# Dilated attention: score products on 64 rows per head, spread over two PSUM tensors, in place of a zero-doubled q

## The chip, the cores and the metric

One NeuronCore of a Trainium2 chip runs the whole two-layer encoder. The metric is the device time of one execution in microseconds (us), as the median of several runs. A profile of one further execution, taken by the hardware profiler, is read beside it. TensorE shows as PE (matmuls) and PEld (weight loads), VectorE as DVE, ScalarE as ACT, GpSimd as POOL, and SyncE, which issues the DMAs, as SP.

## The reference

The model is a trunk of two layers on 512 + 256 tokens of width 1024. Layer 0 has two mixers side by side; the change is in the first, a dilated windowed attention ("mixer A"), which is this, cut to what matters:

```python
for g, (window, dilation) in enumerate(((128, 1), (512, 4), (2048, 16))):   # three head groups of 4 heads
    s = einsum('brnqhd,brnkhd->brnhqk', qb, kband) * 64 ** -0.5             # scores, head size 64
    s = where(valid, s + bias, NEG_INF)                                     # bias by distance
    m = max(s); p = exp(s - m); den = sum(p)
    o = einsum('brnhqk,brnkhd->brnqhd', p / den, vband)
    lse = m + log(den)
...
out = sum over g of softmax(lse over g)[g] * o[g]
```

Everything is float32. The rest of the model (the second mixer, the projections, two expert layers, the neighbourhood attention of layer 1) is not touched.

## The kernel before, in words

The kernel is written out by hand for each engine, with counting semaphores; `run` goes through eight phases, and between two phases all five engines wait for each other (`arrive`, `all_arrived`). Mixer A is phase "a". For each of its three head groups it projects v, q and k from the normed tokens (`Project`, `MixerA.blocks`, 12 blocks of 24 matmuls, then 4 blocks that transpose v), and then runs the attention of that group (`Attention`). Projection blocks land alternately in the two banks of `proj_ps`; ACT copies the even ones out, DVE the odd ones (`copies`, L893).

q is stored zero-doubled: `self.q` has one plane of 128 rows per head, of which the head's own 64 rows hold q times the scale and the other 64 rows are zero. POOL zeroes it once (`pool_zero`, L856), ACT and DVE wait for that at L1023 and L1050, and each q block is copied out in two pieces of 64 rows (L897 to L903). k keeps two heads per plane of 128 rows, so that a score product takes all 128 rows, and the zeros remove the other head.

The attention works on units (`units_a`). A unit is one tile of queries, some heads, and the key tiles near by. Group 0 has 16 units: units 2 to 9 have one head each and 384 keys, the others two heads and 256 keys. Groups 1 and 2 have eight units each with all four heads: four units of 128 queries by 128 keys, then four of 64 by 64.

`Attention.pe` (L420) is a software pipeline over units. In step j TensorE makes the scores of unit j (L428, into bank j % 2 of `score_ps`), the transposes of the probabilities of unit j-2 (L439, into `pT_ps`) and the products with v of unit j-3 (L451, into `o_ps`). Step j's scores wait until the bias step of unit j-2 has read its bank (L426, semaphore `negated`). DVE (`dve`, L464) adds the bias to the scores of unit j and takes the maximum in one pass over PSUM (L484, then `negated`); it waits for the scores and for the transposes of unit j-2, and copies the results of unit j-3 out (L982 to L984). ACT (`act`, L517) copies the transposes of unit j-2 out (L525) and takes the exponentials of unit j, one per head (L533).

Two things run beside the attention of groups 0 and 1. Half way through the units, ACT and DVE split a weight slab of the next group in two parts (`middle`: L844 on ACT, then L849 on DVE, each over 128 x 2048 elements). After the last unit, in steps n to n+3, TensorE makes the first four projection blocks of the next group (`beside`), and the remaining ones follow. Before the attention of group 2 comes the projection of the next mixer's latents (`mix_b.latent_pe`), and ACT and DVE compute its norms before they turn to the attention.

`settle` is a semaphore increment on an engine's own queue that carries a wait in front of narrow matmuls. In the trace one float32 matmul of the code shows as two MATMUL records. A tile is written as rows x columns of the weights: 128\*128 is the whole array, 128\*64 half of its columns, 64\*64 a quarter.

The lines of the bookkeeping that the steps below use:

```python
pe.wait_ge(self.negated if self.bias else self.exped, after(u0 + j - 2))
for i, h in enumerate(u.heads):
    last = pe.matmul(score_ps[:u.nq, j % 2, u.cols(i)], q(u, h), k(u, h), start=True, stop=True)
last.then_inc(self.scored, 1)
```

Of the kernel before, what the change touches and what calls it, by code (L numbers as in the profile page):

```python
# [28 lines left out]
NT = TOK // P  # L29
# [5 lines left out]
AH = 4  # L35
# [31 lines left out]
def after(n):  # L67

    return n + 3
# [87 lines left out]
def program(nc, x_in, gains, w_a, w_qb, w_kvb, w_out, w_c, t5, onehot, rpb, router, w_gate, w_up, w_down,  # L157
            final_g, ident_in, col_mask, q_table, rope_in, token_numbers, y_out):
    es = ExitStack()
    with es:  # L160
# [237 lines left out]
        class Attention:  # L398
# [6 lines left out]
            def __init__(self, name, carve, bias):  # L405
# [11 lines left out]
                self.o_turned = slots(f"{name}_o_turned")  # L417
                self.o_in = slots(f"{name}_o_in")

            def pe(self, pe, units, u0, t0, q, k, v, o_sb, beside=None):  # L420
                n, tile = len(units), 0
                for j in range(n + 4):
                    if j < n:
                        u = units[j]

                        pe.wait_ge(self.negated if self.bias else self.exped, after(u0 + j - 2))  # L426
                        for i, h in enumerate(u.heads):
                            last = pe.matmul(score_ps[:u.nq, j % 2, u.cols(i)], q(u, h), k(u, h), start=True, stop=True)  # L428
                        last.then_inc(self.scored, 1)
                    elif beside:  # L430
                        beside(j - n)
                    if 2 <= j <= n + 1:
                        u, b = units[j - 2], j % 2
                        pe.wait_ge(self.exped, after(u0 + j - 2))
                        pe.wait_ge(self.pT_in, after(u0 + j - 4))
                        if u.kt < P:
                            settle(pe)
                        for i in range(len(u.heads) * len(u.tiles)):
                            last = pe.transpose(pT_ps[:u.kt, b, i * u.nq:(i + 1) * u.nq],  # L439
                                                self.probs[:u.nq, b, i * u.kt:(i + 1) * u.kt], ident[:u.nq, :u.nq])  # L440
                        last.then_inc(self.turned, 1)
                    if 3 <= j <= n + 2:
                        u, b = units[j - 3], (j - 3) % 2
                        pe.wait_ge(self.pT_in, after(u0 + j - 3))
                        pe.wait_ge(self.o_out, after(u0 + j - 4))
                        if u.kt < P:
                            settle(pe)
                        for i, h in enumerate(u.heads):
                            for m, t in enumerate(u.tiles):
                                at = (i * len(u.tiles) + m) * u.nq  # L450
                                last = pe.matmul(o_ps[:u.nq, 0, i * HD:(i + 1) * HD],  # L451
                                                 self.pT[:u.kt, b, at:at + u.nq], v(u, h, t),
                                                 start=(m == 0), stop=(m == len(u.tiles) - 1))
                        last.then_inc(self.summed, 1)
                    if o_sb is not None and j >= 4 and units[j - 4].last:
                        u, b = units[j - 4], tile % 2
                        pe.wait_ge(self.o_out, after(u0 + j - 4))
                        pe.wait_ge(self.o_in, after(t0 + tile - 1))
                        if u.nq < P:
                            settle(pe)  # L460
                        pe.transpose(o_ps[:, 1, :u.nq], o_sb[:u.nq, b], ident[:u.nq, :u.nq]).then_inc(self.o_turned, 1)
                        tile += 1

            def dve(self, dve, units, u0, t0, bias, out, turned_out, beside=None, middle=None):  # L464
                n, tile, done = len(units), 0, 0
                for j in range(n + 4):
                    if middle and j == n // 2 + 1:
                        middle()
                    if j < n:
                        u, b = units[j], j % 2  # L470
                        dve.wait_ge(self.scored, after(u0 + j))
                        if self.bias:
                            dve.wait_ge(self.turned, after(u0 + j - 2))
                            settle(dve)
                            for i, h in enumerate(u.heads):
                                bb = bias(u, h)
                                shape = "p (b r c) -> p b r c" if len(bb.shape) == 4 else None
                                s, o = score_ps[:u.nq, b, u.cols(i)], self.probs[:u.nq, b, u.cols(i)]
                                if shape:
                                    dims = dict(b=bb.shape[1], r=bb.shape[2])  # L480
                                    s, o = s.rearrange(shape, **dims), o.rearrange(shape, **dims)
                                elif len(bb.shape) == 3:
                                    s, o = (y.rearrange("p (b c) -> p b c", b=bb.shape[1]) for y in (s, o))
                                last = dve.tensor_tensor_reduce(o, s, bb, -1.0, HIGH, ALU.add, ALU.min, nmax[:u.nq, j, i:i + 1])  # L484
# [285 lines left out]
        class MixerA:  # L770
# [3 lines left out]
            def __init__(self):  # L774
# [7 lines left out]
                c = Carve(C_PARTS_AT + DC * TOK + SLOTS * DC * SLAB)  # L782
                self.onehot = c(1024)
                assert c.at <= ARENA - 8 * D
                self.q = c(AH, TOK)
                self.vT = c(2, TOK)
                self.bias = [c(AH, 384), c(AH, P), c(AH, P)]
                self.att = Attention("a", c, bias=True)
# [7 lines left out]
                self.t4 = j(NT, AH)  # L796
                assert j.at <= ARENA - DC * D
                self.proj = Project("a")
                self.zeroed = sem("a_zeroed")
                self.tabled = sem("a_tabled")  # L800
                self.mask_set = sem("a_mask_set")
                self.f_ready = sem("a_f_ready")
# [50 lines left out]
                pool.tensor_copy(a_hi[:, 0], self.raw(0)).then_inc(self.slab_hi, 1)  # L853
                self.split_lo(pool, 0)

            def pool_zero(self, pool):  # L856
                pool.memset(self.q, 0.0).then_inc(self.zeroed, 1)

            def blocks(self, g):
                out = []  # L860
                for p in range(3):
# [31 lines left out]
            def copies(self, g):  # L893
                parts = ((0, PROMPT), (PROMPT, SAMPLE))
                out = [self.spread(self.vT[:, pair], g, s, n) for pair in (0, 1) for s, n in parts]

                def heads(pair, s, n):  # L897
                    def copy(eng, bank):
                        for h in range(2):
                            last = self.spread(self.q[:, 2 * pair + h], g, s, n, slice(h * HD, (h + 1) * HD), self.scale)(eng, bank)  # L900
                        return last
                    return copy
                out += [heads(pair, s, n) for pair in (0, 1) for s, n in parts]  # L903
                out += [self.spread(self.k[:, pair], g, s, n) for pair in (0, 1) for s, n in parts]
                for ts in self.v_blocks(g):
                    rows = P if g == 0 or ts[0] < 4 else HD
# [4 lines left out]
                return A_BLOCKS // 2 * g  # L911

            def q_of(self, g):
                return lambda u, h: run_a(self.q[:, h], g, u.tile)

            def k_of(self, g):
                def k(u, h):
                    ap = self.k[:, h // 2]
                    if g == 0:
                        return ap[:, u.tiles[0] * P:(u.tiles[-1] + 1) * P]  # L920
                    return run_a(ap, g, u.tile)
                return k
# [69 lines left out]
            def pe(self, pe):  # L992
# [8 lines left out]
                for g in range(GROUPS):  # L1001
# [2 lines left out]
                    more = g + 1 < GROUPS  # L1004
                    if not more:
                        mix_b.latent_pe(pe)
                    self.att.pe(pe, self.units[g], self.u0[g], self.t0[g], self.q_of(g), self.k_of(g), v, None,
                                (lambda d: self.pe_block(pe, g + 1, d)) if more else None)
                    if more:
# [10 lines left out]
            def act(self, act):  # L1020
                self.split_hi(act, 1)
                self.split_hi(act, 2)
                act.wait_ge(self.zeroed, 1)  # L1023
                self.act_proj(act, 0)
                for g in range(GROUPS):
                    if g + 1 < GROUPS:
# [17 lines left out]
            def dve(self, dve):  # L1044
# [2 lines left out]
                    dve.tensor_copy(self.f[0:12, b * 512:(b + 1) * 512], score_ps[0:12, b, :]).then_inc(self.f_out, 1)  # L1047
                self.split_lo(dve, 1)
                self.split_lo(dve, 2)
                dve.wait_ge(self.zeroed, 1)  # L1050
                self.dve_proj(dve, 0)
                dve.wait_ge(self.bias_in, 16 * GROUPS * (P // CB))
                for g in range(GROUPS):
# [1467 lines left out]

        @block.gpsimd
        def _(pool):
            run(pool, {"mix0": [mix_a.pool_first], "a": [mix_a.pool_zero, mix_b.latent_pool], "b": [mix_a.merge_pool],
                       "moe0": [experts.pool(0), mix_c.pool_early], "c": [mix_c.pool],
                       "moe1": [experts.pool(1)]},
                {"mid0": [mids[0].pool], "moe0": [tails[0].pool_lo], "mid1": [mids[1].pool]})
# [101 lines left out]
```

## Time and profile before

| | us |
|---|---|
| median of 3 runs | 2350.06 |
| lowest, highest | 2348.45, 2350.55 |
| the profiled execution | 2351.68 |
| its span, first to last instruction | 2349.9 |
| PE busy in it | 2172.6 (92% of the span) |
| DVE, ACT, POOL busy in it | 1508.3, 1293.0, 294.0 |

The profiled execution's own time is 1.78 us over its span and 1.62 us over the median of the runs. Starts in the timeline are counted from the span's start. A timeline line merges like instructions that follow each other: start, busy time, engine, line, operation, tile out<-in, shape of the weights, shape of the result, and how many; in brackets stands the idle time before it and what ended it. Matmuls overlap, so that the time from one line's start to the next one's start (a step, below) is what TensorE spent, and the busy time is a little longer.

### The profile page before, as it was taken

Reading aid. Unit: us, or ns where it says so; the run is one execution under the profiler, and the core shown is the slowest. Engines: PE = TensorE matmul, PEld = TensorE weight load, DVE = VectorE, ACT = ScalarE, POOL = GpSimd, SP = SyncE. Lnnn points to the kernel's source line nnn. Section 1 sums busy time; section 2 is a strip of 40 time slices with the busy share of each in tenths; the row PEclk is TensorE's granted clock in tenths of the full one; section 3 lists DMA queues with packets and bytes.
Section 4 is the critical chain, followed back from the end, with each engine's and each line's share of the span. In section 5 each row is a group of like instructions: output and inputs, shape, how many; then the busy total and the mean of one; then the engine's idle time right before and its main releaser. Section 6 shows DMA issues by size and latency. Waiting matters only on the chain. (4 is left out here: it accounts for less than half of the span.)

```text
span 2349.9 us, 32682 instructions
## 1 busy us (share of the span) xinstructions
PE 2172.6 (92%) x11688; PEld 1652.9 (70%) x11688; DVE 1508.3 (64%) x2073; ACT 1293.0 (55%) x1629; POOL 294.0 (13%) x242
## 2 busy tenths in 40 slices
PE   4998999998969999999996999999969999999997
PEld 3787886666846777777764988887756777777774
DVE  4223124556378898898885345444477889889886
ACT  4234143445246777777775334344436777767774
POOL 1000023000001122112203010010000221221210
PEclk9998998999979999999997999999979999999998
DMA  3301104000179999999982111111149999999993
GB/s 133 88 30 48 57 11 157 23 12 1 76 288 395 390 383 383 391 388 383 386 302 103 42 50 42 42 31 73 45 184 400 387 388 391 384 387 391 384 390 138
DMA packets 139604, 503.89 MB, mean 214 GB/s; under 512 B 14935, under 2 KB 23511, under 8 KB 136196
## 3 DMA queue, kind: packets, MB, share of 16 engines
q1 hardware_dynamic: 132292, 477.39, 52.8%
q0 software_dynamic: 6944, 24.38, 4.5%
q8 instruction: 50, 0.82, 0.1%
q10 hardware_dynamic: 288, 1.05, 0.1%
q14 instruction: 30, 0.25, 0.0%
HBM read 472.77 MB, written 31.52 MB: 215 GB/s over the span
## 5 line engine op out<-in xcount | busy, mean ns | idle before, releaser
L2051 DVE TENSOR_TENSOR w_lo<-arena,w_hi_more 128x2048 fp32r<-128x2048 f32 x192 | 431.3, 2286 | 121.5 <-ACT w_hi_more L2047 121.5
L2051 DVE TENSOR_TENSOR w_lo<-arena,w_hi 128x2048 fp32r<-128x2048 f32 x192 | 433.0, 2284 | 22.3 <-ACT w_hi L2047 19.7
L2047 ACT ACTIVATE w_hi<-arena 128x2048 fp32r<-128x2048 f32 x192 | 356.0, 1905 | 21.6 <-PE proj_ps L2065 12.6
L2047 ACT ACTIVATE w_hi_more<-arena 128x2048 fp32r<-128x2048 f32 x192 | 356.4, 1903 | 3.7 <-DMA arena<-w_up 3.3
L750 ACT ACTIVATE arena<-proj_ps 128x512 f32<-128x512 f32 (+6 forms) x78 | 40.1, 514 | 237.7 <-PE proj_ps L736 224.3
L2065 PE MATMUL proj_ps<-w_lo,x_hi 128*96 128x512 f32 x512 | 161.6, 397 | 0.0
L2065 PE MATMUL pT_ps<-w_lo,h_hi 128*96 128x512 f32 x512 | 161.1, 396 | 0.0
L2065 PE MATMUL score_ps<-w_lo,x_hi 128*96 128x512 f32 x512 | 159.7, 393 | 0.0
L661 ACT ACTIVATE arena<-pT_ps 128x512 f32<-128x512 f32 (+3 forms) x140 | 74.9, 535 | 146.1 <-PE pT_ps L596 145.5
L752 DVE COPY arena<-proj_ps 128x256 f32<-128x256 f32 (+6 forms) x44 | 22.5, 511 | 171.5 <-PE proj_ps L736 169.2
L2065 PE MATMUL proj_ps<-w_hi_more,x_lo 128*96 128x512 f32 x368 | 114.9, 393 | 0.0
L2065 PE MATMUL score_ps<-w_hi,x_lo 128*96 128x512 f32 x368 | 114.8, 393 | 0.0
L2065 PE MATMUL score_ps<-w_hi,x_hi 128*96 128x512 f32 x368 | 114.7, 392 | 0.0
L2065 PE MATMUL proj_ps<-w_hi_more,x_hi 128*96 128x512 f32 x368 | 114.6, 392 | 0.0
L2065 PEld LDWEIGHTS proj_ps<-w_lo,x_hi 128*96 128x96 f32 x512 | 83.9, 164 | 36.5 <-issue 0.3
L2065 PEld LDWEIGHTS pT_ps<-w_lo,h_hi 128*96 128x96 f32 x512 | 83.5, 163 | 36.3
L2065 PEld LDWEIGHTS score_ps<-w_lo,x_hi 128*96 128x96 f32 x512 | 82.6, 161 | 35.7
L2268 POOL COPY moe_scatter_idx<-idxT 96x1 uint32 (+1 forms) x30 | 5.5, 182 | 812.5 <-ACT arena L2144 812.5
L736 PE MATMUL proj_ps<-n_hi,c_qk_hi 128*128 128x384 f32 x256 | 102.2, 399 | 3.8 <-POOL n_lo L336 3.8
L583 PE MATMUL score_ps<-arena 128*128 128x256 f32 (+4 forms) x328 | 98.8, 410 | 7.1 <-DVE arena L752 4.8
L736 PE MATMUL proj_ps<-n_hi,a_hi 128*128 128x256 f32 (+1 forms) x288 | 99.5, 346 | 0.0
L736 PE MATMUL proj_ps<-n_lo,a_hi 128*128 128x256 f32 (+1 forms) x288 | 98.3, 341 | 0.0
(249 smaller groups left out, 4830.8 us busy)
## 6 DMA issues: line engine op xcount, KB each, us to landing
arena<-w_gate SPq DMA_DIRECT2D x128, 1024.0 KB, 8.5
arena<-w_up SPq DMA_DIRECT2D x128, 1024.0 KB, 8.2
arena<-w_down SPq DMA_DIRECT2D x128, 1024.0 KB, 6.7
aT<-w_a SPq DMA_DIRECT2D x12, 1024.0 KB, 4.9
arena<-w_c SPq DMA_DIRECT2D x12, 1024.0 KB, 4.8
arena<-w_out SPq DMA_DIRECT2D x2, 4096.0 KB, 16.3
residual_rows<-x SPq DMA_DIRECT2D x12, 512.0 KB, 2.6
arena<-residual_rows SPq DMA_DIRECT2D x6, 1024.0 KB, 7.3
```

Of the source, the lines that this page charges most:

```text
L583: last = pe.matmul(score_ps[:u.nq, j % 2, u.cols(i)], q, keys, start=(k == 0), stop=(k == len(passes) - 1))
L661: act.activation(self.pT[:u.kt, (j - 2) % 4, :w], pT_ps[:u.kt, b, :w], ACT.Copy).then_inc(self.pT_in, 1)
L736: last = pe.matmul(out(bank), a, b, start=(c == 0 and k == 0), stop=(c == n - 1 and k == 2))
L750: return eng.activation(dst, src(bank), ACT.Copy, scale=1.0 if scale is None else scale)
L752: return eng.tensor_copy(dst, src(bank))
L2047: act.activation(self.hi(run, i), self.raw[:, slot], ACT.Copy).then_inc(self.w_hi, 1)
L2051: dve.tensor_tensor(self.lo(run, i), self.raw[:, self.raw_slot(run, i)], self.hi(run, i).bitcast(F32), ALU.subtract).then_inc(self.w_lo, 1)
L2065: last = pe.matmul(bank[:CAP, half], a[:, c], w[:, j, half * 512:(half + 1) * 512], start=(c == 0 and n == 0), stop=(c == DC - 1 and n == 2))
L2268: pool.tensor_copy(self.scatter_idx[:CAP, :], idxT[:CAP, bass.ds(e, 1)]).then_inc(self.relisted, 1)
```

## The change

q becomes `c(2, TOK)`, laid out as k is, two heads to a plane of 128 rows; there are no zeros, no `pool_zero`, no waits for it, and one copy per q block. A score product takes the 64 rows of its own head from q and from k: rows 0 to 63 for heads 0 and 2, rows 64 to 127 for heads 1 and 3. The scores of even heads go to bank 0 and those of odd heads to bank 1 of one PSUM tensor, and the tensors alternate between `score_ps` and `proj_ps` (`scores_of`). Scores are issued by batches that begin with an even head (`begins`): in group 0 the one-head units 2 to 9 go two at a time, every other unit is a batch of its own. A batch waits until the bias step has read the batch before the last one (`read_before`), and the wait goes through `settle`. Since `proj_ps` now holds scores, the first projection block beside the last units waits for the bias step of the last unit, and in group 2 TensorE waits until the latents are copied out (`all_out`) before the first scores.

```diff
+            def begins(self, units, j):
+                return units[j].heads[0] % 2 == 0
+            def batch(self, units, j):
+                return sum(self.begins(units, i) for i in range(j + 1)) - 1
+            def read_before(self, units, j):
+                firsts = [i for i in range(len(units)) if self.begins(units, i)]
+                b = self.batch(units, j)
+                return firsts[b - 1] - 1 if b >= 2 else -1
+            def scores_of(self, units, j, h):
+                u = units[j]
+                at = h // 2 * u.nk if len(u.heads) == 4 else 0
+                return (score_ps, proj_ps)[self.batch(units, j) % 2][:u.nq, h % 2, at:at + u.nk]
+            def pe_scores(self, pe, units, u0, j, q, k):
+                if not self.begins(units, j):
+                    return
+                pe.wait_ge(self.negated, after(u0 + self.read_before(units, j)))
+                settle(pe)
+                ends = [i for i in range(j + 1, len(units)) if self.begins(units, i)] + [len(units)]
+                for i in range(j, ends[0]):
+                    for h in units[i].heads:
+                        last = pe.matmul(self.scores_of(units, i, h), q(units[i], h), k(units[i], h), start=True, stop=True)
+                    last.then_inc(self.scored, 1)
             def pe(self, pe, units, u0, t0, q, k, v, o_sb, beside=None):
                     if j < n:
-                        u = units[j]
-
-                        pe.wait_ge(self.negated if self.bias else self.exped, after(u0 + j - 2))
-                        for i, h in enumerate(u.heads):
-                            last = pe.matmul(score_ps[:u.nq, j % 2, u.cols(i)], q(u, h), k(u, h), start=True, stop=True)
-                        last.then_inc(self.scored, 1)
+                        self.pe_scores(pe, units, u0, j, q, k)
                     elif beside:
+                        if j == n:
+                            pe.wait_ge(self.negated, after(u0 + n - 1))
                         beside(j - n)
...
                                 shape = "p (b r c) -> p b r c" if len(bb.shape) == 4 else None
-                                s, o = score_ps[:u.nq, b, u.cols(i)], self.probs[:u.nq, b, u.cols(i)]
+                                s, o = self.scores_of(units, j, h), self.probs[:u.nq, b, u.cols(i)]
                                 if shape:
...
                 assert c.at <= ARENA - 8 * D
-                self.q = c(AH, TOK)
+                self.q = c(2, TOK)
                 self.vT = c(2, TOK)
...
                 self.proj = Project("a")
-                self.zeroed = sem("a_zeroed")
                 self.tabled = sem("a_tabled")
...
-            def pool_zero(self, pool):
-                pool.memset(self.q, 0.0).then_inc(self.zeroed, 1)
-
             def blocks(self, g):
...
-                def heads(pair, s, n):
-                    def copy(eng, bank):
-                        for h in range(2):
-                            last = self.spread(self.q[:, 2 * pair + h], g, s, n, slice(h * HD, (h + 1) * HD), self.scale)(eng, bank)
-                        return last
-                    return copy
-                out += [heads(pair, s, n) for pair in (0, 1) for s, n in parts]
+                out += [self.spread(self.q[:, pair], g, s, n, scale=self.scale) for pair in (0, 1) for s, n in parts]
                 out += [self.spread(self.k[:, pair], g, s, n) for pair in (0, 1) for s, n in parts]
...
             def q_of(self, g):
-                return lambda u, h: run_a(self.q[:, h], g, u.tile)
+                return lambda u, h: run_a(self.q[h % 2 * HD:(h % 2 + 1) * HD, h // 2], g, u.tile)
                 def k(u, h):
-                    ap = self.k[:, h // 2]
+                    ap = self.k[h % 2 * HD:(h % 2 + 1) * HD, h // 2]
                     if g == 0:
...
                         mix_b.latent_pe(pe)
+                        mix_b.lat.all_out(pe, NT)
                     self.att.pe(pe, self.units[g], self.u0[g], self.t0[g], self.q_of(g), self.k_of(g), v, None,
...
                 self.split_hi(act, 2)
-                act.wait_ge(self.zeroed, 1)
                 self.act_proj(act, 0)
...
                 self.split_lo(dve, 2)
-                dve.wait_ge(self.zeroed, 1)
                 self.dve_proj(dve, 0)
...
         def _(pool):
-            run(pool, {"mix0": [mix_a.pool_first], "a": [mix_a.pool_zero, mix_b.latent_pool], "b": [mix_a.merge_pool],
+            run(pool, {"mix0": [mix_a.pool_first], "a": [mix_b.latent_pool], "b": [mix_a.merge_pool],
                        "moe0": [experts.pool(0), mix_c.pool_early], "c": [mix_c.pool],
```

## Rows read from the trace of the kernel before

**Rows 1.** Windows: busy time of each engine in seven stretches; PEclk 1.00 is full speed.

```profile
core 0: us, PE busy (x) PEld busy (x) DVE busy (x) ACT busy (x) POOL busy (x), PEclk, DMA share, GB/s
103.90:110.80 6.90, 4.56 (x10) 3.42 (x11) 3.45 (x9) 2.09 (x5) 0.00 (x0) 0.51 0.10 43
110.80:124.90 14.10, 14.10 (x94) 11.22 (x92) 6.05 (x34) 11.11 (x27) 0.00 (x0) 1.00 0.06 19
124.90:128.00 3.10, 0.20 (x2) 0.00 (x0) 3.09 (x7) 0.64 (x2) 0.00 (x0) 0.98 0.00 0
128.00:134.70 6.70, 6.62 (x23) 5.84 (x24) 2.09 (x14) 3.36 (x12) 0.00 (x0) 0.50 0.01 2
134.70:142.40 7.70, 7.70 (x60) 7.19 (x58) 3.81 (x24) 5.60 (x16) 0.00 (x0) 1.00 0.10 35
206.40:214.60 8.20, 8.16 (x79) 7.39 (x77) 3.57 (x30) 8.20 (x36) 0.00 (x0) 1.00 0.11 36
214.60:219.10 4.50, 0.05 (x1) 0.00 (x0) 3.43 (x15) 2.05 (x5) 0.00 (x0) 0.72 0.00 0
```

**Rows 2.** Timeline, PE, first head group: start us, busy us, line, tile, shape, count.

```profile
106.24 4.85 PE L428 MATMUL score_ps<-arena 128*128 128x256 f32 x10 [3.39 <-DVE arena L752]
110.93 0.60 PE L439 MATMUL pT_ps<-ident,arena 128*128 128x128 f32 x4
...
117.11 0.86 PE L428 MATMUL score_ps<-arena 128*128 128x384 f32 x2
117.81 0.49 PE L439 MATMUL pT_ps<-ident,arena 128*128 128x128 f32 x3
...
129.38 2.02 PE L428 MATMUL score_ps<-arena 128*128 128x256 f32 x4
131.20 0.85 PE L439 MATMUL pT_ps<-ident,arena 128*128 128x128 f32 x3
...
138.00 1.08 PE L428 MATMUL score_ps<-arena 128*128 128x256 f32 x4
138.92 0.60 PE L439 MATMUL pT_ps<-ident,arena 128*128 128x128 f32 x4
...
142.37 0.48 PE L736 MATMUL proj_ps<-n_hi,a_hi 128*128 128x512 f32 x1
```

**Rows 3.** Timeline, PE, the next mixer: products into halves of the output rows (L608).

```profile
390.55 0.60 PE L596 MATMUL pT_ps<-ident,arena 128*128 128x128 f32 x4
390.99 1.02 PE L583 MATMUL score_ps<-arena 128*128 128x512 f32 x2
...
396.37 0.60 PE L596 MATMUL pT_ps<-ident,arena 128*128 128x128 f32 x4
396.90 1.09 PE L608 MATMUL o_ps<-arena 128*64 128x128 f32 x16
397.93 1.12 PE L583 MATMUL score_ps<-arena 128*128 128x512 f32 x2
```

**Rows 4.** Timeline, single lines of POOL, ACT and DVE around the first group.

```profile
44.41 2.66 POOL L857 MEMSET arena<- 128x3072 f32 x1 [18.31 <-DVEq L272]
...
55.98 0.60 ACT L750 ACTIVATE arena<-proj_ps 128x512 f32<-128x512 f32 x1 [7.88 <-PE proj_ps L736]
...
108.47 0.42 DVE L484 CUSTOM_DVE_ANT_0 arena<-score_ps,arena 128x256 f32<-128x256 f32 x1 [2.48 <-issue]
...
122.98 1.89 ACT L844 ACTIVATE a_hi<-aT 128x2048 fp32r<-128x2048 f32 x1
...
142.59 0.09 DVE L484 DVE_READ_ACCUMULATOR2_ANT nmax<- 128x1 f32 x1
```

**Rows 5.** Timeline, second head group: PE and DVE at its opening, PE late in it.

```profile
202.13 4.54 PE L428 MATMUL score_ps<-arena 128*128 128x128 f32 x24 [3.31 <-issue]
...
203.66 0.29 DVE L484 CUSTOM_DVE_ANT_0 arena<-score_ps,arena 128x128 f32<-128x128 f32 x1 [1.63 <-PE score_ps L428]
...
221.02 1.12 PE L428 MATMUL score_ps<-arena 128*64 128x64 f32 x8
```

**Rows 6.** Timeline, third head group: PE near its opening, ACT near its end.

```profile
335.43 0.88 PE L428 MATMUL score_ps<-arena 128*128 128x128 f32 x5 [2.06 <-DVE nmax L484]
...
349.08 0.35 ACT L533 ACTIVATE arena<-arena,nmax 64x64 f32<-64x64 f32 x1 [0.37 <-DVE nmax L484]
```

## The prediction, made before the changed kernel was run

> **What bounds the kernel now.** I read the windows first, stage by stage, then the timeline of TensorE, and then the lines of the other engines at the places where TensorE waits. The change touches the attention of the three head groups only, so the question is in which of these stretches the scores stand on the path.
>
> In group 0 TensorE is the bound: from 110.8 to 124.9 it is busy all 14.10 us, while DVE works 6.05 and ACT 11.11 [rows 1]. Before that, it runs at the lower clock level, 1.2 GHz (0.51); it had been idle for 3.39 us until DVE's last copy [rows 1, 2]. In the middle ACT starts its slab split at 122.98 [rows 4], DVE's half follows, and TensorE does 0.20 us of work in 3.10 [rows 1]. After that it is the bound again, first at 0.50 of the clock for 6.7 us, then at full clock [rows 1].
>
> In group 1 it is different: from 206.4 to 214.6 ACT is busy 8.20 of 8.20 us, with the exponentials and copies of four heads per unit [rows 1]. There faster scores bring nothing. Only the opening (ACT waits for DVE, DVE for the first scores) and the stretch after the second split, which holds TensorE up for 4.50 us [rows 1], hang on them. In group 2 TensorE waits 2.06 us for DVE near the opening, and ACT waits 0.37 us near the end [rows 6].
>
> **What goes for nothing.** The zeroing is 2.66 us on POOL at 44.41, and ACT's first copy of a projection starts at 55.98 after 7.88 us idle [rows 4]: the wait for the zeros was long met. Without that cover it would be worth those 2.66 us. The halved q copies lie behind projection blocks in the same way, since ACT waits for TensorE there; uncovered, each would be worth one copy, 0.60 us [rows 4]. The new wait for the latents in group 2 holds back scores that afterwards wait 2.06 us for DVE [rows 6]; a copy like that of 0.60 us fits in there. Behind it on TensorE's queue stand only those scores.
>
> **The price of a score step.** A one-head unit of 384 keys takes 117.81 - 117.11 = 0.70 us, a two-head unit of 256 keys 0.92 at full clock and 1.82 at the low one [rows 2]. If the two halves of the rows work side by side, two heads take the time of one. No row shows a product on rows 64 to 127. The nearest is L608, where two heads go to two halves of the columns: 16 matmuls of 128 columns in 397.93 - 396.90 = 1.03 us, 0.064 each, against 0.11 for a transpose of 128 columns (four in 390.99 - 390.55 = 0.44) [rows 3]. So halves do run in parallel. The bounds are none of a step saved, or half; I take half.
>
> **The price of a changed tile.** In front of L608 the same four transposes take 0.53 instead of 0.44, and the first product behind it is busy 1.12 instead of 1.02 [rows 3]: 0.09 on the way in, 0.10 on the way out. In its 1.03 us, 16 times 0.055 (half of 0.11) leave 0.15 more, which may belong to it as well. So a batch pays 0.19 to 0.35 for its two changes; I take 0.30, and 0.40 at the low clock, since part of it doubles there. `settle` itself I take for free: it stands in front of narrow matmuls already.
>
> **Group 0, the opening.** Up to the first transposes, 8 matmuls of 256 columns and 2 of 384 take 110.93 - 106.24 = 4.69 us, 1.67 ns per column [rows 2]. Unit 0 has 1024 columns, 1.71 us; half of it is 0.85, so DVE begins that much before 108.47 [rows 4]. Units 0 and 1 then end near 108.0 (106.24 + 2 times 0.85). The batch of units 2 and 3 (1536 columns, halved 1.28) starts when DVE has done unit 0, two passes of 0.42 after 107.62, so near 108.5, and ends near 109.8; the transposes start near 110.0 instead of 110.93, 0.9 earlier, but at the low clock (0.4 lost). Up to ACT's split, before has the steps of units 3 to 8, six times 0.70; after has three batches of 0.70 + 0.30, which is 1.2 less. Together 1.7; some of it is lost to ACT and DVE, which are short of time in the opening: I take 1.5, and it passes whole through the split, for the split follows the units.
>
> **Group 0, behind the split.** Unit 10 is hidden by the stall. Units 11 and 12 run at the low clock: 0.91 - 0.40 = 0.5 each. With 1.0 us less work at the low clock, as much of what follows falls into it, and costs 0.5 back. Units 13 to 15 save 0.46 - 0.30 = 0.16 each, 0.5 together. New is the wait for the last bias step: it ends at 142.68 [rows 4] where the first projection block began at 142.37 [rows 2]; 0.4 lost. What queues behind it is the whole projection of group 1. Sum of group 0: 1.5 + 1.0 - 0.5 + 0.5 - 0.4 = 2.1 us.
>
> **Groups 1 and 2.** In the opening of group 1 DVE starts 1.53 us after the first score [rows 5]; its eight matmuls of 128 columns are most of that, half saved is 0.6 (0 to 0.75). Behind the split, unit 7 is 8 matmuls busy for 1.12 [rows 5], already in a narrow tile, so no change is added: 0.5. The wait for its last bias step falls under the products with v. Group 2: at most ACT's 0.37, I take 0.3. Sum: 1.4 us.
>
> **The sum** is 2.1 + 1.4 = 3.5 us. The profiled execution took 2351.68, 1.62 above the median of the runs, and would take 2348.2; from the median, 2346.5. That is 0.15%, and about 0.2% (4.7 us) is what a measurement of this kernel can tell from no change.
>
> **The rivals.**
>
> *A, the low clock stays away.* If TensorE, with another rhythm of work, didn't fall to 1.2 GHz behind the first split, 6.62 us of work at 0.50 would take 3.3 less [rows 1], and units 11 and 12 would save 0.16 each in place of their net 0.5: 3.5 + 3.3 - 0.2 = 6.6, 2343.5. Against it: the stall grows by some 0.6 us, and the second one, of 4.50, fell too. For it: the first stall, of 3.10, was the shorter one, and the work in front of it changes.
>
> *B, the low clock stays longer.* The stall before it is longer, and the narrow matmuls behind it are shorter. Half of 6.7 us more at the low level would cost 1.7: 1.8 saved, 2348.3.
>
> *C, the halves overlap in order only.* Each product is two matmuls in a row on the same rows. If a matmul never passes an earlier one, the second of one head runs beside the first of the next, and four take the time of three, eight of five. Two heads then save a quarter of a step: opening 0.1 (at the low clock the first transposes start no earlier), the cold units 0.45 - 0.40, the warm ones 0.23 - 0.30, the wait -0.4, so group 0 loses 0.4; group 1 gains 0.9, group 2 0.2. Sum 0.7: 2349.4. L608 cannot tell: in such an order its 16 matmuls take nine slots of 0.11, 0.99 in all, and 1.03 was measured [rows 3]. The Trainium skill (TensorE: Matmul & The Clock Gate, Part 3: Packing small matmuls) states this rule: matmuls are in program order at start and at end. By that rule the sum is that of C. The step of L608 agrees with it as well as with full overlap.
>
> *D, the halves don't overlap.* Then only the changes of tile are left: three batches in the opening 0.9, two cold units 0.8, three warm ones 0.9, the wait 0.4, in the groups 1 and 2 about nothing: 3.0 slower, 2353.0. It decides as soon as a two-head step saves less than the 0.30 that it pays, a third of its 0.92. For it: nothing shows row halves in parallel; against it: column halves do.
>
> **How the numbers follow.** The forecast has 0.50, A 0.12, B 0.08, C 0.15, D 0.15. The predicted time is the forecast's, 2346.5. Its own range is 2343.5 to 2349, from the price of a change (0.19 to 0.35, about 1 us either way over the batches that count), the opening of group 1 and where the clock level moves. With the rivals the range is 2342.8 to 2353.2: below lies a part of A, above a part of D whose changes cost more. Faster by over 0.2% are A and two fifths of the forecast: 0.32. Slower by over 0.2% is D with changes at the upper price and a longer low clock, and a little of B: 0.10. The remaining 0.58 is within 0.2%.
>
> **What would show it.** Right: in the timeline a pair of 384-key heads takes about 0.70, the transposes behind it start 0.1 to 0.2 later than in a line without a change; TensorE's wait at the first split grows; ACT stays full in group 1. Wrong: a pair that takes 1.4 (D) or 1.05 (C); another clock behind the splits (A, B); a wait of over 0.5 us in front of the projection of group 1 or 2; a slower opening of group 0 because the batch of units 2 and 3 delays the first transposes.

## The result, and the profile after

The changed kernel takes 2366.29 us (median of 7 runs, 2363.16 to 2372.97), the kernel before, run beside it, 2350.55: a ratio of 1.007, 95% interval 1.005 to 1.0089. It is slower by 15.7 us and lies outside the range.

The profiled execution is the slowest of the seven (2372.97, span 2371.0). Their mean granted clocks go from 0.944 to 0.952, and the time falls as the clock rises; the kernel before has 0.960. So I read the windows first, for the clock. Each stretch goes from a group's first scores to the first product of what follows. The three of the kernel before:

```profile
106.20:142.30 36.10, 33.08 (x184) 27.58 (x184) 16.30 (x84) 21.75 (x59) 0.00 (x0) 0.84 0.04 15
202.10:223.60 21.50, 16.93 (x128) 15.72 (x128) 10.57 (x77) 14.86 (x64) 0.00 (x0) 0.76 0.08 26
331.40:356.70 25.30, 18.07 (x162) 16.08 (x160) 12.55 (x92) 18.86 (x80) 15.62 (x20) 0.86 0.11 33
```

The same of the kernel after (columns as in [rows 1]):

```profile
core 0: us, PE busy (x) PEld busy (x) DVE busy (x) ACT busy (x) POOL busy (x), PEclk, DMA share, GB/s
106.80:154.60 47.80, 45.98 (x184) 34.45 (x185) 17.32 (x85) 22.26 (x60) 0.00 (x0) 0.50 0.03 12
215.10:237.50 22.40, 19.95 (x128) 17.50 (x128) 10.58 (x77) 15.19 (x64) 0.00 (x0) 0.50 0.08 25
346.40:376.80 30.40, 23.00 (x160) 19.81 (x160) 11.42 (x91) 19.07 (x77) 15.58 (x20) 0.57 0.09 28
```

Group 0 is 11.7 us longer, group 1 0.9, group 2 with the step into the next mixer 5.1: 17.7 of the 21.1 by which the spans differ. The other 3.4 lie in the start (0.6), in the two projections behind groups 0 and 1 (0.7 and 1.1) and behind the last stretch (1.0). DVE and ACT have about as much to do as before (in group 0 17.32 and 22.26 us against 16.30 and 21.75). What differs is the clock: in groups 0 and 1 it never leaves 1.2 GHz, though TensorE is busy 45.98 of 47.80 us; before, it came back at 110.8 and 134.7 [rows 1].

TensorE's timeline in group 0, which answers to [rows 2]:

```profile
106.86 1.22 PE L449 MATMUL score_ps<-arena 64*128 64x256 f32 x4 [3.34 <-issue]
107.85 1.09 PE L449 MATMUL proj_ps<-arena 64*128 64x256 f32 x4
109.42 1.65 PE L449 MATMUL score_ps<-arena 64*128 64x384 f32 x4 [0.48 <-DVE nmax L513]
111.00 1.97 PE L468 MATMUL pT_ps<-ident,arena 128*128 128x128 f32 x8
...
135.44 1.51 PE L480 MATMUL o_ps<-arena 128*128 128x64 f32 x6 [1.28 <-DVE arena L1003]
136.89 1.23 PE L449 MATMUL proj_ps<-arena 64*128 64x256 f32 x4
138.04 0.90 PE L468 MATMUL pT_ps<-ident,arena 128*128 128x128 f32 x3
...
154.65 0.77 PE L765 MATMUL proj_ps<-n_hi,a_hi 128*128 128x512 f32 x1
```

The two halves of the rows do run side by side: two heads of 256 keys take 138.04 - 136.89 = 1.15 us, against 1.82 at the same clock before [rows 2]. The wait at the split has shrunk to 1.28, only because TensorE arrives late. So the scores became cheaper in cycles, and all products of the group run at half the clock.

### The profile page after: what moved, and what is told of

The parts are those of the page before. It is cut to its first block and busy times, and to the rows that moved or that the text cites. A ratio compares the mean times of both kernels' runs of the same rounds, so it can differ in the third digit from the quotient of the medians.

```text
span 2371.0 us, 32695 instructions
## 1 busy us (share of the span) xinstructions
PE 2196.4 (93%) x11688; PEld 1668.0 (70%) x11688; DVE 1505.4 (63%) x2067; ACT 1290.2 (54%) x1623; POOL 291.2 (12%) x241
## 3 DMA queue, kind: packets, MB, share of 16 engines
q10 hardware_dynamic: 288, 1.05, 0.1%
## 5 line engine op out<-in xcount | busy, mean ns | idle before, releaser
L779 ACT ACTIVATE arena<-proj_ps 128x512 f32<-128x512 f32 (+5 forms) x72 | 36.5, 507 | 242.4 <-PE proj_ps L765 229.1
```

Of the source, the lines that this page charges most:

```text
L779: return eng.activation(dst, src(bank), ACT.Copy, scale=1.0 if scale is None else scale)
```

## The experiments

Two theories at first. R: score products on 64 rows don't bring the clock to 2.4 GHz, those on 128 rows do. O: the new order, banks and waits keep it down. Ratios are to the kernel before, run beside each; fences are windows or timelines with the columns of above.

**Full rows in the new order.** The zeroing and the copies of q by heads are as before the change, too.

```diff
-                self.q = c(2, TOK)
+                self.q = c(AH, TOK)
...
-                return lambda u, h: run_a(self.q[h % 2 * HD:(h % 2 + 1) * HD, h // 2], g, u.tile)
+                return lambda u, h: run_a(self.q[:, h], g, u.tile)
...
-                    ap = self.k[h % 2 * HD:(h % 2 + 1) * HD, h // 2]
+                    ap = self.k[:, h // 2]
```

> The kernel after, but with the four zero-doubled q planes again, so that every score product takes all 128 rows; batches, banks and waits are the new ones. Theory R (products on 64 rows leave TensorE at 1.2 GHz, products on 128 rows bring it to 2.4): the granted clock comes back some 5 us after the first scores of group 0, as in the kernel before, group 0's attention takes 35 to 37.5 us in place of 47.8, and the whole 2349 to 2354. Theory O (the new order, banks and waits keep the clock down): group 0 stays at 0.50 throughout; without the overlap its 7168 score columns cost 12 us more than in the kernel after, so 58 to 60 us, and the whole is over 2376.

2350.44 us, ratio 0.9991 (0.9979 to 1.0002). Windows of the three groups:

```profile
105.70:141.80 36.10, 31.79 (x184) 26.27 (x184) 16.85 (x87) 21.52 (x59) 0.00 (x0) 0.91 0.04 15
201.60:223.70 22.10, 17.14 (x128) 15.70 (x128) 10.57 (x77) 14.80 (x64) 0.00 (x0) 0.81 0.08 26
333.10:358.70 25.60, 19.62 (x160) 17.27 (x160) 12.36 (x91) 18.53 (x77) 15.62 (x20) 0.80 0.11 33
```

The clock comes back, group 0 takes the 36.10 us of before, and the whole time is that of before: O falls. On the whole time, order, banks and waits cost nothing that can be measured. Within group 0 they do cost something: the 36.10 us come about at a mean clock of 0.91 in place of 0.84. TensorE's timeline at full clock shows the price:

```profile
116.75 1.51 PE L449 MATMUL score_ps<-arena 128*128 128x384 f32 x4
...
119.04 0.50 PE L468 MATMUL pT_ps<-ident,arena 128*128 128x128 f32 x3
119.73 0.85 PE L480 MATMUL o_ps<-arena 128*128 128x64 f32 x6 [0.19 <-DVE arena L1013]
120.42 1.51 PE L449 MATMUL proj_ps<-arena 128*128 128x384 f32 x4
```

A pair of one-head units takes 120.42 - 116.75 = 3.67 us here, against 3.30 in the order of before (two times 1.65, as the kernel before with fill shows below). In the new order two products with v follow each other with only the short transposes between them, and the second waits for DVE.

**64 rows, not side by side.** This takes the overlap away and leaves the score products as long as before.

```diff
-run_a(self.q[h % 2 * HD:(h % 2 + 1) * HD, h // 2], g, u.tile)
+run_a(self.q[0:HD, h // 2], g, u.tile)
...
-                    ap = self.k[h % 2 * HD:(h % 2 + 1) * HD, h // 2]
+                    ap = self.k[0:HD, h // 2]
```

> The kernel after, but odd heads too take rows 0 to 63 (of q and k of their pair, so that their scores are those of the even heads): products on 64 rows that cannot run side by side, and take TensorE as long as those of the kernel before. Theory R (it is the 64 rows): the clock stays at 0.50 through group 0; its 7168 score columns take 23.9 us in place of about 12, group 0's attention 56 to 60 us, and the whole 2376 to 2390. Theory S (it is the shorter time of the score products, with TensorE waiting more in between): the clock comes back as in the kernel before, group 0 takes 35 to 38 us, the whole 2348 to 2354.

2386.35 us, ratio 1.0143 (1.0122 to 1.0163), as R had it. Group 0:

```profile
106.50:164.40 57.90, 57.44 (x184) 42.28 (x185) 17.41 (x85) 22.38 (x60) 0.00 (x0) 0.50 0.03 10
```

**Full rows for the first two tiles of each group.**

```diff
+                return a[:, h // 2] if u.tile < 2 else a[h % 2 * HD:(h % 2 + 1) * HD, h // 2]
```

> The kernel after, but the score products of the first two query tiles of each group take all 128 rows of q and k (both heads' products in one sum), and only the later ones 64. Theory R with a clock that products on 64 rows hold once it is up: it rises to 2.4 GHz some 5 us after the first scores of group 0, holds up to ACT's slab split, and stays low behind it up to the projection; group 0 takes 38 to 42 us, the whole 2353 to 2359. Theory R with a clock that falls back as soon as the products on 64 rows begin: up for some 3 to 8 us, group 0 44 to 48 us, the whole 2361 to 2367. Theory O: as the kernel after, low throughout, over 2366.

2359.63 us (nine runs from 2354.22 to 2368.09), ratio 1.0041 (1.0026 to 1.0057). Group 0 of the profiled run, the fastest, up to the split, a part of that, and behind the split:

```profile
110.00:126.80 16.80, 13.46 (x93) 9.97 (x91) 8.15 (x33) 10.77 (x26) 0.00 (x0) 1.00 0.05 16
116.56:124.40 7.84, 7.43 (x52) 5.22 (x51) 2.90 (x18) 5.43 (x12) 0.00 (x0) 1.00 0.09 32
126.80:146.90 20.10, 19.14 (x81) 15.32 (x82) 7.29 (x45) 9.62 (x29) 0.00 (x0) 0.50 0.04 14
```

The scores on 64 rows begin at 116.56. From there to 124.40 the clock that the full rows had brought up stays at 1.00; after the wait at the split, 64-row products don't bring it back in 19 us. The median lies just above the expected range, and the spread of the runs suggests that this doesn't always go so.

**Each score product twice.** The same halves side by side, for twice as long.

```diff
+                    for _ in range(2):
                         for h in units[i].heads:
                             last = pe.matmul(self.scores_of(units, i, h), ...
```

> The kernel after, with each unit's score products issued twice to the same place: still 64 rows, still side by side, but as much time of TensorE in scores as in the kernel before. Theory R: the clock stays at 0.50 in group 0, which takes 58 to 61 us (12 more), the whole 2378 to 2390. Theory S: the clock comes back, group 0 takes 35 to 38 us, the whole 2348 to 2354.

2355.05 us, ratio 1.0019 (1.0007 to 1.003). Here R falls in this form. Groups 0 and 1:

```profile
106.60:146.00 39.40, 35.40 (x232) 26.99 (x232) 16.81 (x86) 21.71 (x59) 0.00 (x0) 0.89 0.04 15
205.80:227.50 21.70, 17.29 (x192) 15.58 (x192) 10.57 (x77) 14.86 (x64) 0.00 (x0) 0.77 0.08 27
```

With twice the score work, group 0 takes 39.4 us in place of 47.8, because the clock comes back; group 0 and the whole are a little longer than the 35 to 38 and 2348 to 2354 that were expected for that case. So 64 rows as such don't hold it down. Two more runs ask what does: the amount of work (L), or half of the array lying idle (H).

**Full rows, half the columns.** Zero-doubled planes as in the first run; only the first half of each unit's keys is computed.

```diff
+                    pe.matmul(score_ps[:, b, :], ident[:], x[:, 0, 0:512], start=True, stop=True)
                     pe.matmul(score_ps[0:12, b, :], self.table[0:33, :], ...
...
+                        n = units[i].nk // 2
-                        last = pe.matmul(self.scores_of(units, i, h), q(units[i], h), k(units[i], h), ...
+                        last = pe.matmul(self.scores_of(units, i, h)[:, :n], q(units[i], h), k(units[i], h)[:, :n], ...
```

> New order with the zero-doubled planes (all 128 rows), but each score product computes the first half of its keys only (the other scores are left as they were in PSUM): as much work of the array as in the kernel after, on full rows. Theory L (the clock comes back only with as much work of the array in the score products as before, rows times columns, however it is laid out): 0.50 throughout group 0, its attention 46 to 50 us, the whole 2362 to 2372. Theory R (it is products on 64 rows that leave it low): the clock comes back, group 0 31 to 35 us, the whole 2343 to 2351.

2357.98 us, ratio 1.0023 (1.0012 to 1.0033). Its projections begin 3.6 us later than in the kernel after (51.74 against 48.13), behind the two products that give PSUM a first content. The three groups:

```profile
110.00:142.00 32.00, 26.98 (x185) 25.35 (x185) 16.88 (x88) 21.28 (x60) 0.00 (x0) 0.82 0.05 17
201.70:225.10 23.40, 22.45 (x129) 21.10 (x129) 10.65 (x77) 15.28 (x64) 0.00 (x0) 0.53 0.07 24
335.40:367.00 31.60, 25.89 (x161) 23.57 (x161) 11.65 (x91) 19.07 (x77) 15.58 (x20) 0.57 0.09 26
```

Group 0 goes as R had it, groups 1 and 2 as L, and the whole lies between the two ranges. Full rows with half the work are enough in one group and not in the others.

**64 rows, never side by side, twice.** The two edits of the second and the fourth run together.

> The kernel with odd heads on rows 0 to 63 too, and each score product issued twice: 64 rows at a time and never side by side, but for twice as long as in the kernel before, so as many rows times columns as there. Theory L (it is the amount of work in the array, rows times columns): the clock comes back; at 2.4 GHz the doubled products cost 12 us more than those of before, group 0 48 to 55 us, the whole 2366 to 2380. Theory H (64 rows must not lie idle while the others work): the clock stays at 0.50, each repeat costs 24 us at that level in group 0 alone, group 0 80 to 84 us, the whole 2420 to 2440.

2414.14 us, ratio 1.027 (1.0251 to 1.0289). Groups 0, 1 and 2:

```profile
106.80:187.80 81.00, 81.00 (x232) 58.47 (x233) 17.51 (x85) 22.62 (x60) 0.00 (x0) 0.50 0.02 7
248.70:283.50 34.80, 34.76 (x192) 32.68 (x192) 10.75 (x77) 15.86 (x64) 0.00 (x0) 0.50 0.05 17
394.00:421.70 27.70, 22.26 (x224) 20.41 (x224) 11.61 (x91) 18.99 (x78) 15.58 (x20) 0.89 0.11 31
```

In group 0 it is H: TensorE is busy for 81.00 of 81.00 us, with as many rows times columns as before, and stays at 1.2 GHz. In group 2, where it came in at full clock, the same products kept it, so the whole came out below H's 2420 to 2440. The Trainium skill (TensorE: Matmul & The Clock Gate, Part 1) ties the level to how busy TensorE has been of late; these 81 us, in which the trace shows no gap, don't agree.

**Fill.** If the trouble is that the clock is not raised again, it should not fall. Products on full rows, whose results nobody reads, go where TensorE waits.

```diff
+        def fill(pe, n):
+            for _ in range(n):
+                pe.matmul(o_ps[:, 1, :], ident[:], x[:, 0, 0:512], start=True, stop=True)
...
+                    if j == 2 and self.name == "a" and not beside:
+                        fill(pe, 2)
...
+                        if j == n // 2 + 2 and self.name == "a" and beside:
+                            fill(pe, 3 if n == 16 else 4)
                         pe.wait_ge(self.pT_in, after(u0 + j - 3))
...
+                    if g < 2:
+                        fill(pe, 3)
                     self.proj.all_out(pe, self.half(g) + A_BLOCKS // 2)
```

In the kernel before:

> The kernel before, with full-row products (ident against a tile of x, 512 columns, to a bank that nobody reads) put where TensorE waits: 3 ahead of groups 0 and 1, 3 and 4 at the slab splits of groups 0 and 1, 2 near the opening of group 2. If such work keeps the clock at 2.4 GHz over the waits: the opening of group 0 takes 2.4 us in place of 4.69, what runs behind the split 3.3 less, groups 1 and 2 together 1 to 2 less; the whole 2343 to 2347. If the clock falls all the same: the fill costs at most its overhang, 2350 to 2354.

2340.54 us, ratio 0.9955 (0.9939 to 0.9971): more than expected. Groups 0 and 1, then two units of the timeline:

```profile
105.40:136.60 31.20, 30.42 (x190) 24.39 (x190) 16.24 (x84) 21.66 (x59) 0.00 (x0) 1.00 0.05 18
196.40:215.60 19.20, 17.49 (x136) 13.86 (x136) 10.22 (x74) 14.46 (x63) 0.00 (x0) 1.00 0.07 23
```

```profile
116.23 0.86 PE L434 MATMUL score_ps<-arena 128*128 128x384 f32 x2
116.93 0.49 PE L445 MATMUL pT_ps<-ident,arena 128*128 128x128 f32 x3
117.26 0.78 PE L459 MATMUL o_ps<-arena 128*128 128x64 f32 x6
117.88 0.86 PE L434 MATMUL score_ps<-arena 128*128 128x384 f32 x2
```

In the kernel after:

> The kernel after with the same fill. Theory R, with a clock that the products on 64 rows hold once it is up (as for some 17 us in the run with the first two tiles on full rows): 2.4 GHz through group 0, which takes 29 to 33 us, 3 less than the kernel before with the fill by the forecast's own sum; the whole 2340 to 2345. If they hold it only for a time: low again at some point within a group, group 0 34 to 45 us, the whole 2350 to 2363, and it differs from run to run. If the fill doesn't hold the clock over the waits: as the kernel after, 2366 or more.

2341.02 us, ratio 0.996 (0.9945 to 0.9974). Groups 0 and 1, then group 0 from its first scores to the fill at the split, a stretch in which all scores are on 64 rows:

```profile
105.90:137.00 31.10, 28.18 (x190) 20.16 (x190) 16.81 (x86) 21.25 (x59) 0.00 (x0) 1.00 0.05 18
196.80:215.70 18.90, 15.46 (x136) 11.35 (x136) 10.48 (x78) 14.52 (x63) 0.00 (x0) 1.00 0.07 24
105.91:122.76 16.85, 14.84 (x103) 10.70 (x104) 7.65 (x40) 11.46 (x30) 0.00 (x0) 1.00 0.05 18
```

```profile
115.10 0.92 PE L453 MATMUL score_ps<-arena 64*128 64x384 f32 x4
115.95 0.55 PE L474 MATMUL pT_ps<-ident,arena 128*128 128x128 f32 x3
116.33 0.78 PE L488 MATMUL o_ps<-arena 128*128 128x64 f32 x6
116.95 0.50 PE L474 MATMUL pT_ps<-ident,arena 128*128 128x128 f32 x3
117.64 0.85 PE L488 MATMUL o_ps<-arena 128*128 128x64 f32 x6 [0.19 <-DVE arena L1011]
118.42 0.92 PE L453 MATMUL proj_ps<-arena 64*128 64x384 f32 x4
...
137.07 0.50 PE L773 MATMUL proj_ps<-n_hi,a_hi 128*128 128x512 f32 x1 [0.17 <-DVE nmax L521]
```

With the fill the clock is 1.00 in groups 0 and 1 of both kernels, and their times agree within the intervals. This splits the loss: within that noise all of the 15.7 us is the clock's, and the change as a whole brings next to nothing, although TensorE has 2.2 us less to do in group 0 (28.18 against 30.42). The timeline shows why. A pair of units takes 118.42 - 115.10 = 3.32 us, as before the change (2 times 117.88 - 116.23 = 1.65). With full rows in the same new order it took 3.67, so the halves save 0.35 and the order had cost 0.37. Set against the kernel before, the scores save 1.40 - 0.85 = 0.55, but now the second unit's product with v waits for DVE to empty the one bank of the first (0.19 idle, and 0.17 in which the transposes in front of it drain).

A mixed version was no better:

```diff
+            def rows(self, a, g, u, h):
+                return a[h % 2 * HD:(h % 2 + 1) * HD] if g == 0 and u.tile not in (0, 3) else a
```

> Zero-doubled q planes as in the kernel before, the new order and banks, the same fill; products on 64 rows only in group 0 for the tiles 1, 2, 4 and 5, on 128 rows in the opening, behind the split and in groups 1 and 2. Theory R: the clock stays or comes back on the full rows and is held on the 64; group 0 takes 29 to 33 us, the whole 2342 to 2347. If halves don't hold the clock: low from tile 1 on up to the split or from tile 4 on, 2350 to 2360.

2341.54 us, ratio 0.9962 (0.995 to 0.9974), group 0 in 31.5 us at 1.00.

**Two banks for the products with v**, in both kernels with the fill, to take that wait away (the fill goes to the spare columns of the second bank).

```diff
-                        pe.wait_ge(self.o_out, after(u0 + j - 4))
+                        pe.wait_ge(self.o_out, after(u0 + j - 5))
...
-                                last = pe.matmul(o_ps[:u.nq, 0, i * HD:(i + 1) * HD],
+                                last = pe.matmul(o_ps[:u.nq, b, i * HD:(i + 1) * HD],
```

> The kernel after with the fill, and with two PSUM banks in turn for the products with v, so that these wait for DVE's evacuation of the unit before last, not of the last one. If that wait is what eats the row halves' gain at 2.4 GHz (0.19 of idle and about 0.17 of drain in front of it, in each pair of units): two units of 384 keys take 2.9 to 3.0 us in place of 3.32, group 0 1.5 to 2.5 less than the 31.16 with one bank, the whole 2337 to 2340. If DVE or ACT set the pace themselves: the wait shows up elsewhere, two units stay at 3.3, 2340 to 2342.

> The kernel before with the fill and two banks for the products with v. There TensorE never waited for DVE between the opening and the split, so nothing moves by either theory: two units of 384 keys 3.30 us, group 0 31 us, the whole 2339 to 2342.

The kernel after with both: 2341.85 us, ratio 0.9958 (0.9943 to 0.9972). The kernel before with both: 2339.07, 0.9946 (0.9934 to 0.9958). Groups 0 and 1 of the first and a part of its group 1, then a pair of its units, then groups 0 and 1 of the second:

```profile
106.30:135.70 29.40, 27.56 (x196) 21.37 (x196) 16.59 (x87) 21.06 (x60) 0.00 (x0) 1.00 0.06 19
195.50:218.40 22.90, 20.89 (x144) 18.21 (x144) 10.62 (x79) 15.06 (x64) 0.00 (x0) 0.70 0.06 21
199.70:213.40 13.70, 13.70 (x78) 12.20 (x78) 7.56 (x50) 10.51 (x41) 0.00 (x0) 0.50 0.06 22
```

```profile
115.05 0.92 PE L453 MATMUL score_ps<-arena 64*128 64x384 f32 x4
...
117.23 0.78 PE L488 MATMUL o_ps<-arena 128*128 128x64 f32 x6
117.94 0.92 PE L453 MATMUL proj_ps<-arena 64*128 64x384 f32 x4
```

```profile
106.30:136.90 30.60, 30.23 (x196) 25.63 (x196) 16.14 (x84) 21.54 (x59) 0.00 (x0) 1.00 0.05 18
196.70:215.20 18.50, 17.34 (x144) 15.46 (x144) 10.10 (x74) 13.76 (x59) 0.00 (x0) 1.00 0.08 25
```

The wait was it: a pair now takes 117.94 - 115.05 = 2.89 us, and group 0 is 1.2 us shorter than with full rows. But in group 1 of the profiled run the clock fell in spite of the fill, with 64-row scores running, and group 1 took 4.4 us more than with full rows (22.9 against 18.5). The whole missed the expected 2337 to 2340. The last run keeps 64 rows to group 0 alone (zero-doubled planes and full rows in groups 1 and 2):

```diff
+            def rows(self, a, g, h):
+                return a if g else a[h % 2 * HD:(h % 2 + 1) * HD]
```

> Zero-doubled planes, new order, the fill and two banks for the products with v; 64-row products in group 0 only, full rows in groups 1 and 2. If the halves' gain is real where the clock is held: group 0 in 29 to 30 us at 1.00 of the clock, 1.2 less than with full rows and the same fill and banks; groups 1 and 2 keep 2.4 GHz as there, and the whole is 2336 to 2340. If the halves' lower load shows later: low clock in group 1 (some 14 us, 4 us longer), 2340 to 2344.

2338.16 us, ratio 0.9955 (0.9941 to 0.9969):

```profile
106.00:135.20 29.20, 27.56 (x196) 21.36 (x196) 16.46 (x87) 21.08 (x60) 0.00 (x0) 1.00 0.06 19
195.00:213.90 18.90, 17.41 (x145) 15.45 (x145) 10.51 (x79) 14.18 (x62) 0.00 (x0) 1.00 0.09 30
```

Group 0 keeps its gain of 1.4 us and group 1 its clock. On the whole time this run and the full rows with fill and two banks can't be told apart. By their ratios both beat the kernel before by about 0.5% and the kernel after by 1.1 to 1.2%.

## Why the prediction was wrong

**The step that failed** is the clock. In "Group 0, the opening" the transposes were taken to start "near 110.0 instead of 110.93, 0.9 earlier, but at the low clock", and behind the split, "With 1.0 us less work at the low clock, as much of what follows falls into it, and costs 0.5 back". Both take it that the low stretch ends as it did before, whatever TensorE does in it. The runs show that it doesn't: in the same new order, full rows bring the level back (0.91 in group 0), the halves leave it at 0.50 through all 47.8 us of group 0.

**Rival B** had the right sign ("the low clock stays longer", after narrower work) and the wrong size: it prolonged the low stretch behind the split by half of 6.7 us, and the low level took the whole of groups 0 and 1. The price of that was in the rows: at 0.50, 6.62 us of work stood for 3.3 lost [rows 1]. None of the cases let the low level last through a group; with 33 us of TensorE's work in group 0, that alone would have carried the range far above 2353.2.

**Full overlap** was right. At 2.4 GHz a pair of 384-key heads takes 0.85 us up to the transposes, in place of 1.40; the forecast had 0.70 and 0.1 to 0.2 behind it. C (1.05) and D (1.40) fall. By the Trainium skill's rule (TensorE: Matmul & The Clock Gate, Part 3) that matmuls start and end in program order, C would be expected; the measured step does not agree with that reading.

**The price of a changed tile** was right: 0.85 - 0.70 = 0.15 in the scores, 0.38 - 0.33 = 0.05 in the transposes behind, 117.94 - 117.23 = 0.71 against 0.62 in the products in front, 0.09: together 0.29, taken as 0.30.

**The gain at full clock** was mis-sized. Up to the split, three batches were to save 1.2 us, for TensorE was "the bound". It was, in the order of before. The sum priced the new waits and the tile changes, and put the order of the batches at nothing. With one bank for the products with v, that order costs 0.37 us a pair even with full rows (3.67 against 3.30), about what the halves save, and group 0 gains 31.23 - 31.16 = 0.07 (first scores at 105.41 and 105.91, first projection block at 136.64 and 137.07). The Trainium skill (TensorEngine Tiling (Array Packing), PSUM Bottleneck) says in general that emptying PSUM may become the limit once products are packed. The trace agrees in part: the second bank brought a pair from 3.32 to 2.89 us, but the same wait of 0.19 stands with full rows in the new order, so here it comes from the order and not from the packed products.

**The free parts** were free: from the first product of the projection to the first scores it takes 58.3 us before (47.92 to 106.24) and 58.7 after (48.13 to 106.86), so without the zeroing and the halved copies no time is saved. The new wait for the last bias step shows 0.17 idle at full clock; with the drain in front of it, the last products with v take 137.07 - 135.89 = 1.18 us up to the projection, in place of 136.64 - 135.83 = 0.81: 0.37, taken as 0.4.

**What stays open** is what, in the mix of products, brings the level back. It isn't 64 rows as such (twice the products, side by side, did it), nor busy time alone (81 us didn't), nor the sum of rows times columns (that of the kernel before, never side by side, didn't). Full rows with half the columns did it in one group of three. One rival is untested: the doubled products that were never side by side spread their work over more than twice the time, so no run tells the amount of work from how densely it comes.

## What to carry to other kernels

Where TensorE comes out of its waits at the low clock, as here, work that looks wasted, such as rows of zeros, may be part of what brings the clock back; before making products cheaper, look in the windows at what brought the level back each time. Cheap full-row products in the places where TensorE waits gave some 10 us here (2340.54 against 2351.46), with no change to the computation. And when one engine's step shrinks or moves, ask which buffer it shares with the next engine: a gain of 0.4 us a pair (3.30 to 2.89) was hidden behind one bank. Price a new order by itself, too; a time that comes out equal (36.10 us twice) can hide a dearer order under a better clock.

## What the runs showed of the hardware

TensorE stayed at 1.2 GHz through 81.00 us in which it was busy all the time. Products on rows 0 to 63 and 64 to 127 run side by side (1.15 us against 1.82, at that level). Issuing them twice made the kernel faster than issuing them once, 2355.05 against 2366.29. And the level, once up, was often kept by the same products that didn't raise it: 16.85 us at 1.00 in the kernel after with fill, from its first scores to the fill at the split. It was not always kept: with two banks it fell in group 1 and stayed at 0.50 for 13.7 us.
